# Weight-stationary products of a decoder trunk: three 256-column matmuls per k tile in place of one of 512 and one of 256

**Trace summary.** How to read it: one execution, slowest core, us unless ns; L and a number is a source line. 1 busy time by engine, 2 the same in 40 slices (tenths; PEclk the granted TensorE clock), 3 DMA queues, 4 the chain that set the end, 5 groups by cost and what they waited for, 6 DMA issues and landing times.

```text
span 2407.1 us, 30065 instructions
## 1 busy us (share of the span) xinstructions
PE 2387.4 (99%) x12555; PEld 2054.4 (85%) x12555; DVE 1496.4 (62%) x2073; ACT 1122.7 (47%) x1561; POOL 25.4 (1%) x60
## 2 busy tenths in 40 slices
PE   8999999999999999999999999999999999999998
PEld 7988888888888888888889888888888888888886
DVE  5676666667556555566686765666764665565566
ACT  4544454455345344344455454444543443443443
POOL 2000000000000000000000000000000000000001
PEclk9999999999999999999999999999999999999999
DMA  8655555646655655555556545556465556555553
GB/s 284 230 182 163 170 166 167 238 152 234 209 193 187 194 184 193 194 184 198 197 172 207 178 158 180 170 191 209 148 239 192 192 192 193 191 190 189 190 189 117
DMA packets 230040, 457.98 MB, mean 190 GB/s; under 512 B 7488, under 2 KB 12912, under 8 KB 228752
## 3 DMA queue, kind: packets, MB, share of 16 engines
q1 hardware_dynamic: 228288, 444.91, 56.2%
q0 software_dynamic: 1616, 11.14, 1.2%
HBM read 452.35 MB, written 3.67 MB: 189 GB/s over the span
## 4 chain that ended last, share of the span: by engine, by line
PE 97%; DVE 1%; DMA 1%; ACT 1%; SPq 0%; issue 0%; DVEq 0%; ACTq 0%
PE pw L516 32%; PE pw L519 16%; PE pw L531 15%; PE pw L532 15%; PE pw L533 15%; PE pa L620 1%; PE pa L696 1%; DMA gains<-in_idx_k_norm_b_dram 1%; PE pa L617 1%; PE pa L587 0%; DMA raw<-in_w_in_dram 0%; PE pa L704 0%; ACT w_hi L848 0%; PE pw L556 0%; PE pa L674 0%; SPq L380 0%
## 5 line engine op out<-in xcount | busy, mean ns | idle before, releaser
L1109 DVE TENSOR_TENSOR w_lo<-raw,w_hi 128x1024 fp32r<-128x1024 f32 (+1 forms) x804 | 971.5, 1225 | 636.1 <-ACT w_hi L848 628.7
L848 ACT ACTIVATE w_hi<-raw 128x1024 fp32r<-128x1024 f32 (+2 forms) x820 | 847.4, 1046 | 962.8 <-PE pw L533 513.5
L516 PE MATMUL pw<-act_a,w_hi 128*128 128x512 f32 (+1 forms) x3456 | 1067.6, 390 | 2.0 <-DVE w_lo L1109 1.0
L519 PEld LDWEIGHTS pw<-act_a,w_lo 128*128 128x128 f32 x3456 | 646.4, 188 | 130.5
L519 PE MATMUL pw<-act_a,w_lo 128*128 128x256 f32 (+1 forms) x3456 | 671.8, 276 | 0.0
L516 PEld LDWEIGHTS pw<-act_a,w_hi 128*128 128x128 f32 x3456 | 528.4, 189 | 5.0 <-DVE ikw L1272 1.5
L531 PE MATMUL pw<-w_hi,act_b 128*128 128x512 f32 x1216 | 474.3, 390 | 0.1
L533 PE MATMUL pw<-w_hi,act_b 128*128 128x512 f32 x1216 | 473.2, 389 | 0.0
L532 PE MATMUL pw<-w_lo,act_b 128*128 128x512 f32 x1216 | 473.2, 389 | 0.0
L531 PEld LDWEIGHTS pw<-w_hi,act_b 128*128 128x128 f32 x1216 | 228.2, 188 | 48.0 <-DVE act_b L1406 0.9
L533 PEld LDWEIGHTS pw<-w_hi,act_b 128*128 128x128 f32 x1216 | 228.2, 188 | 47.5
(11 more groups left out here) (178 smaller groups left out, 1147.6 us busy)
## 6 DMA issues: line engine op xcount, KB each, us to landing
raw<-in_w_up_dram SPq DMA_DIRECT2D x128, 1024.0 KB, 5.3
raw<-in_w_down_dram SPq DMA_DIRECT2D x128, 1024.0 KB, 5.2
raw<-in_w_in_dram SPq DMA_DIRECT2D x124, 1024.0 KB, 5.2
raw<-in_w_out_dram SPq DMA_DIRECT2D x32, 1024.0 KB, 5.1
work<-in_ln_g_dram POOLq DMA_DIRECT2D x4, 1024.0 KB, 6.1
work<-in_ln_b_dram POOLq DMA_DIRECT2D x4, 1024.0 KB, 8.3
raw<-in_w_in_dram SPq DMA_DIRECT2D x7, 512.0 KB, 10.0
raw<-in_w_in_dram SPq DMA_DIRECT2D x8, 288.0 KB, 3.0
```

Of the source, the lines that this page charges most:

```text
L516: nc.tensor.matmul(both, hi[:, i, cols], act_a[:, k, :, FROM[c]:SEQ], start=(k == 0), stop=False)
L519: last = nc.tensor.matmul(pw[:, b, n_tok:2 * n_tok], lo[:, i, cols], act_a[:, k, 0, FROM[c]:SEQ], start=False, stop=(k == KT - 1))
L848: nc.scalar.activation(unit_hi(c, u)[:, i:PAIR, :], raw[:, PAIR * u + i:PAIR * (u + 1), 0:WIDTH[c]], ACT.Copy) \
L1109: V.tensor_tensor(unit_lo(c, u)[:, i:PAIR, :], raw[:, PAIR * u + i:PAIR * (u + 1), 0:WIDTH[c]], unit_hi(c, u)[:, i:PAIR, :].bitcast(F32), ...
```

**Starting point.**

| | value |
|---|---|
| median of 3 executions | 2406.94 us (2406.66 to 2409.99) |
| span of the profiled execution | 2407.1 us |
| PE busy | 2387.4 us (99%), 12555 matmuls |
| weight loads (PEld) busy | 2054.4 us (85%) |
| VectorE (DVE) busy | 1496.4 us (62%) |
| ScalarE (ACT) busy | 1122.7 us (47%) |
| granted TensorE clock | full in all 40 slices of the span |

**Computes.**

```python
def hybrid_mixer(x, w_in, w_out, ...):
    h = x @ w_in                      # 2048 x 8848: queries, keys, values of the heads, index queries
    aq, ak, av, bq, bk, bv, cq, ck, cv, iq, ik, iw = jnp.split(h, SPLIT_POINTS, axis=-1)
    ...
    return mixed @ w_out

for l in range(DEPTH):
    m = hybrid_mixer(x, w_in[l], w_out[l], ...)
    x = layer_norm(ALPHA * x + m, ln1_g[l], ln1_b[l])
    hdn = jnp.square(jax.nn.relu(x @ w_up[l]))          # 2048 x 8192
    x = layer_norm(ALPHA * x + hdn @ w_down[l], ln2_g[l], ln2_b[l])
```

**Modification.** Feature chunks other than the index queries issue three matmuls of 256 columns for each k tile and bank, all into the first half of the bank. The former form is kept, as `index_unit`, for index queries alone. ScalarE alone takes the finished products of the mixer (`take_turned`), where it copied a half and VectorE added. In the MLP, ScalarE writes relu of the product to `half` (`relu_hidden`), and VectorE multiplies it by the product in PSUM, where it added two halves and then took the squared relu in a second pass. The counts that waits use follow (`HALVED` in place of `FEATS` and `UPS_BEFORE`).

```diff
@@ -118,8 +118,7 @@
             used[b] += 1
         if kind == "token":
             order = order[TT:] + order[:TT]
-    FEATS = [sum(k == "feature" for k in KIND[:c]) for c in range(ALL)]
-    UPS_BEFORE = [sum(KIND[d] == "feature" and d % NC >= MLP0 for d in range(c)) for c in range(ALL)]
+    HALVED = [sum(FROM[d] > 0 or (KIND[d] == "feature" and d % NC >= MLP0) for d in range(c)) for c in range(ALL)]

     HID_L = QUARTERS * KT - (HC - TT)
     N_SOFT = (G - 1) * TT
@@ -245,7 +244,6 @@
         mix_ready = sem("mix_ready")
         rows_relu = sem("rows_relu")
         ht_ps = sem("ht_ps")
-        hid_ready = sem("hid_ready")
         b_hi = sem("b_hi")
         b_ready = sem("b_ready")
         kidx_var = sem("kidx_var")
@@ -503,6 +501,26 @@
             def feature_unit(c, u):

                 hi, lo = unit_hi(c, u), unit_lo(c, u)
+                pe.wait_ge(lo_ready, c * UNITS + u + 1)
+                for n, b in enumerate(BANKS[c]):
+                    if u == 0:
+
+                        wait_bank(c, b)
+                    cols = slice(n * P, (n + 1) * P)
+                    for i in range(PAIR):
+                        k = PAIR * u + i
+                        x_hi, x_lo = act_a[:, k, 0, :], act_a[:, k, 1, :]
+                        nc.tensor.matmul(pw[:, b, 0:SEQ], hi[:, i, cols], x_hi, start=(k == 0), stop=False)
+                        nc.tensor.matmul(pw[:, b, 0:SEQ], hi[:, i, cols], x_lo, start=False, stop=False)
+                        last = nc.tensor.matmul(pw[:, b, 0:SEQ], lo[:, i, cols], x_hi, start=False, stop=(k == KT - 1))
+                    if u == UNITS - 1:
+                        last.then_inc(bank_full[b], 1)
+                if u < UNITS - 1:
+                    last.then_inc(unit_free, 1)
+
+            def index_unit(c, u):
+
+                hi, lo = unit_hi(c, u), unit_lo(c, u)
                 n_tok = SEQ - FROM[c]
                 pe.wait_ge(lo_ready, c * UNITS + u + 1)
                 for n, b in enumerate(BANKS[c]):
@@ -747,7 +765,9 @@
                         if lc == OUT0 and u % 2 == 0:

                             pe.wait_ge(mix_ready, TT * G * layer + u + 2)
-                        if KIND[c] == "feature":
+                        if FROM[c] > 0:
+                            index_unit(c, u)
+                        elif KIND[c] == "feature":
                             feature_unit(c, u)
                         elif c == 0 and u == 0:
                             pe.wait_ge(first_k_lo, 1)
@@ -855,11 +875,21 @@
                     n_tok = SEQ - FROM[c]
                     nc.scalar.activation(half[:, n, FROM[c]:SEQ], pw[:, b, n_tok:2 * n_tok], ACT.Copy).then_inc(half_copied, 1)

+            def take_turned(c, dst):
+                for n, b in enumerate(BANKS[c]):
+                    act.wait_ge(bank_full[b], USES[c][b] + 1)
+                    nc.scalar.activation(dst[:, n, :], pw[:, b, 0:SEQ], ACT.Copy).then_inc(bank_free[b], 1)
+
+            def relu_hidden(c):
+                for n, b in enumerate(BANKS[c]):
+                    act.wait_ge(bank_full[b], USES[c][b] + 1)
+                    nc.scalar.activation(half[:, n, :], pw[:, b, 0:SEQ], ACT.Relu).then_inc(half_copied, 1)
+
             def hidden_hi(c):

                 k0 = HC * ((c % NC - MLP0) % Q_CHUNKS)
-                for n in range(HC):
-                    act.wait_ge(hid_ready, HC * UPS_BEFORE[c] + n + 1)
+                for n, b in enumerate(BANKS[c]):
+                    act.wait_ge(bank_free[b], USES[c][b] + 1)
                     nc.scalar.activation(act_b[:, k0 + n, 0, :], hidden[:, n, :], ACT.Copy).then_inc(b_hi, 1)

             def turned_hidden_hi(layer, t):
@@ -1028,8 +1058,11 @@
                         continue
                     for u in range(UNITS):
                         split_hi(c, u)
-                        if u == AHEAD - 1 and lc > 0 and KIND[c - 1] == "feature":
-                            copy_halves(c - 1)
+                        if u == AHEAD - 1 and lc > 0:
+                            if FROM[c - 1] > 0:
+                                copy_halves(c - 1)
+                            elif KIND[c - 1] == "feature":
+                                take_turned(c - 1, k_t if lc - 1 in KCH else q_t)
                         if (lc, u) == (IKW + 1, 4):
                             act.wait_ge(kidx_var, layer + 1)
                             power(seed[:, 0:TT], seed_ln[:, 0:TT], mv[:, :, 1], 1.0).then_inc(kidx_seed, 1)
@@ -1083,7 +1116,7 @@
                         if j == 1 and u >= UNITS - TT:
                             turned_hidden_hi(layer, u - (UNITS - TT))
                         if u == AHEAD - 1 and KIND[c - 1] == "feature":
-                            copy_halves(c - 1)
+                            relu_hidden(c - 1)
                             hidden_hi(c - 1)

             for layer in range(DEPTH):
@@ -1116,7 +1149,7 @@
             def add_halves(c, dst):
                 for n, b in enumerate(BANKS[c]):

-                    dve.wait_ge(half_copied, HC * FEATS[c] + n + 1)
+                    dve.wait_ge(half_copied, HC * HALVED[c] + n + 1)
                     V.tensor_tensor(dst[:, n, FROM[c]:SEQ], pw[:, b, 0:SEQ - FROM[c]], half[:, n, FROM[c]:SEQ], ALU.add) \
                         .then_inc(bank_free[b], 1)

@@ -1130,11 +1163,8 @@
                 k0 = HC * ((c % NC - MLP0) % Q_CHUNKS)
                 layer, quarter = c // NC, (c % NC - MLP0) // Q_CHUNKS
                 for n, b in enumerate(BANKS[c]):
-                    dve.wait_ge(half_copied, HC * FEATS[c] + n + 1)
-                    V.tensor_tensor(hidden[:, n, :], pw[:, b, 0:SEQ], half[:, n, :], ALU.add).then_inc(bank_free[b], 1)
-                    dve.wait_ge(bank_free[b], USES[c][b] + 1)
-                    V.scalar_tensor_tensor(out=hidden[:, n, :], in0=hidden[:, n, :], scalar=0.0, in1=hidden[:, n, :],
-                                           op0=ALU.max, op1=ALU.mult).then_inc(hid_ready, 1)
+                    dve.wait_ge(half_copied, HC * HALVED[c] + n + 1)
+                    V.tensor_tensor(hidden[:, n, :], pw[:, b, 0:SEQ], half[:, n, :], ALU.mult).then_inc(bank_free[b], 1)
                 for n in range(HC):
                     k = k0 + n
                     dve.wait_ge(b_hi, hidden_count(layer, quarter, k))
@@ -1510,8 +1540,10 @@
                         if u == AHEAD - 1 and lc > 0:
                             if lc - 1 == IKW:
                                 take_ikw(c - 1)
-                            elif KIND[c - 1] == "feature":
-                                add_halves(c - 1, k_t if lc - 1 in KCH else q_t)
+                            elif FROM[c - 1] > 0:
+                                add_halves(c - 1, q_t)
+                            elif KIND[c - 1] != "token":
+                                pass
                             elif lc - 1 < OUT0:
                                 for t in range(TT):
                                     take_values(c - 1, t)
```

**Outcome.** The kernel now needs 1.4% more time.

The changed kernel takes 2443.11 us (2442.64 to 2444.89) against 2407.88 us before: a ratio of 1.0143 with a 95% interval of 1.0130 to 1.0155. It is 35 us slower.

The account below looks back on a forecast made before the run. TensorE was taken to bound the kernel (chain 97% PE). 2944 pairs x -0.0035 us gave -10 us, with sooner-free banks counted as nothing: 2398 us, 8 times in 10 between 2386 and 2428.

Parts of the forecast that it names:

- That TensorE sets the end: Where the change acts, TensorE bounds the kernel (chain 97% PE), so its time per k tile and bank is what counts.
- That the drains count for nothing: ScalarE drains the mixer's banks alone and banks come free a little sooner, but PE hardly waits for them: counted as nothing.
- The price of a short step: Per tile, three short steps take 0.345 us against 0.348 to 0.350; over 2944 pairs of full width, -10 us.
- That a load just fits under a short matmul: Consecutive weight loads with a short matmul ahead stand about 0.11 us apart, so short steps already run at that spacing.
- The way to the other side: Unbroken short matmuls leave loads no long one to catch up under: 0.120 us each, 35 us added, about 2442 us; slower: 0.26.

**Why the prediction was wrong.**

The change made the kernel slower, 2443.11 us against 2407.88, because it issues three matmuls with three weight loads for a tile (one k tile of one bank) in which two had sufficed, and each of these matmuls costs about 13 ns beyond its columns (12 to 16 ns in all six widths measured from 256 to 512). In streams of one width, in a program without the decoder, a 512-column matmul took 0.2267 us and one of 256 columns 0.1198. The 256 further columns cost 0.1069 us, one cycle of 2.4 GHz each; at that rate 512 columns are 0.2133 and 256 are 0.1067, and both widths are 13 ns above. Three short ones are 0.36 us; the pair of a long and a short was 0.3485, 2 ns more than the sum of the two streams' prices; and 2944 tiles x 0.0115 us are 34 us. PE's busy time rose by 34.9 us.

**That TensorE sets the end: right.** The chain was 97% PE before and after, and the loss grew in proportion: with the 512-column matmul cut in two in the MLP's 1920 tiles alone it was 22.7 us, or 11.8 ns for a tile, and in all 2944 tiles 35.1 us, 11.9 ns for a tile.

**That the drains count for nothing: right.** A version of the kernel before with only the 512-column matmul cut in two, which keeps both half banks, the additions and the second pass on VectorE, took 2443.51 us, the same as the full change. VectorE's busy time fell by 70 us and the end did not move.

**The price of a short step: this term of the sum failed.** I forecast 2398 us from 3 x 0.115 = 0.345 us for a tile, where 0.115 us was the distance between starts of the two short matmuls that stood between long ones. After the change it measured 0.120. Five nanoseconds times 8832 matmuls are 44 us, more than the whole effect and all but 1 us of the 45 us between forecast and measurement. The step read was not the price: in a program of such groups alone, two long and two short matmuls, the start distances were 0.232, 0.234, 0.114 and 0.116 us, while in pure streams they were 0.2267 and 0.1198. Part of what a short one costs shows up in the long ones' distances. The sum of the group, 0.697 us for two tiles, is sound; its division between the widths is not. The trace of the kernel before also has stretches of 512-column matmuls alone, in the token chunks:

```profile
599.63 0.39 PE L532 MATMUL pw<-w_lo,act_b 128*128 128x512 f32 x1
...
603.94 0.39 PE L533 MATMUL pw<-w_hi,act_b 128*128 128x512 f32 x1
```

From the first of these rows to the last are 19 steps, of 0.227 us each. Against that the pair's 0.3485 leaves 0.1215 us for the short one, and three of those give 0.3645 us: 47 us slower instead of 10 us faster, too much, but with the right sign. That one comparison would have turned the forecast around.

**That a load just fits under a short matmul: right, and not enough.** I took it that the step would therefore be the load's 0.11 us. A matmul of 224 or 192 columns does step at the load's pace: the changed kernel with these widths in all k tiles but the first, which leaves out part of the sum, took 2374.21 and 2373.62 us, the same for both, and pure streams of them stepped by 0.1117 and 0.1114 us. That this floor is the load's is shown by 128 columns behind loads of half the weight columns, which stepped by about 0.060 us. But 256 columns and their 13 ns are longer than that, so the matmul sets the step, and there is no slack left for a faster step.

**The way to the other side: its size was right, its cause was not.** The rival said that in an unbroken run of short matmuls the loads no longer catch up under a long one, so that a short step costs 0.120 us, 35 us in all and 2442 us, and the measurement fell on it. The reason does not hold: behind full loads the step goes on falling to 0.111 us when the columns do, and the 512-column stream carries the same 13 ns. Loads can run ahead under a long matmul, but that gains nothing over a whole group: in groups 384/384/192/192 a short one followed another after 0.09 us, and the group still took 0.572 us, where the streams of one width sum to 0.570. The number itself was luck: 0.120 was 0.235 - 0.115, the difference of two distances inside the mix, both of them off; by the prices of pure streams 256 further columns cost 0.107 us. This way had the smaller chance of the two although both came from the same rounded rows, and the text itself said that the term was less certain than its size; a range to 2428 us was narrower than that sentence allowed.

The Trainium skill, page "TensorE: Matmul & The Clock Gate", section "Back-to-back issue gap", gives columns / 2.4 + 2.5 ns as the gap of an isolated matmul at full clock, and says that for short ones this counts too little, because the loads are not in it. The streams here, of float32r matmuls with a load each, show 13 ns in place of 2.5. An estimate by that formula alone is 0.325 us for the pair and 0.3275 for three short ones, 7 us in all, so the change would have looked nearly free. The Trainium skill, same page, section "LDWEIGHTS (loading the stationary operand)", has columns / 1.2, 107 ns for 128 columns; the floor measured here, 0.111 us, is 4 ns above it.

What the 13 ns consist of is not settled. They might belong to the matmul or to its load, since every matmul here has one. Repeating the same weights did not lower them (0.120 us). Loads of 96, 64 and 32 weight columns lowered the 256-column step to 0.1159, 0.1134 and 0.1150 us but raised the 512-column one from 0.2267 to 0.2300, 0.2298 and 0.2316 us, so neither a constant nor a fixed part of the load's columns describes both.

**What to carry to other kernels.**

Where TensorE is on the path all the time, price a change by the number of matmuls as well as by the columns, and take each width's price from a stretch of that width alone, or take whole periods and never the distances inside a mix. A few nanoseconds for a matmul, times thousands of them, is the whole effect: when the rows are rounded to 10 ns, average over a long stretch before choosing the sign. Work saved on engines that are not on the path, here 70 us on VectorE, does not pay for a third matmul.

**What the runs showed of the hardware that was not expected.**

- The order of the same matmuls changes their sum. A 512 and a 256 together took 0.3534 us in turn, 0.3485 in groups of two, 0.3509 in groups of four and 0.349 in groups of eight. In the kernel, 512 and 256 columns in turn took 2418.40 us against 2408.43 for groups of two, 10 us more. Why the sum does not go steadily with the length of the groups is open.
- A step inside a mix can be shorter than the floor of 0.111 us that holds in streams of one width: in groups 384/384/192/192 the second short matmul starts 0.09 us after the first, but the group takes 0.572 us, no less than the 0.570 of pure streams.
- A repeated load of the same weights is as dear as a new one: 0.120 us a step in both streams.
- In a program that issues streams of matmuls alone, without a pause between them, the granted clock fell in a stream of 64-column matmuls, which came behind streams of 192 and 128 columns; it was full again within the 256-column stream that followed from 123.56 us on. Stretches of that program (us, then busy us and count of PE, PEld, ACT and POOL, granted clock, DMA share, GB/s):

```profile
107.00:113.00 6.00, 6.00 (x56) 6.00 (x56) 0.00 (x0) 0.00 (x0) 1.00 0.01 3
113.60:118.00 4.40, 4.40 (x40) 4.40 (x40) 0.00 (x0) 0.00 (x0) 0.95 0.00 0
118.00:123.00 5.00, 5.00 (x25) 5.00 (x25) 0.00 (x0) 0.00 (x0) 0.50 0.00 0
123.60:128.00 4.40, 4.40 (x22) 4.40 (x23) 0.00 (x0) 0.00 (x0) 0.52 0.01 4
128.00:133.00 5.00, 5.00 (x44) 5.00 (x43) 0.00 (x0) 0.00 (x0) 1.00 0.00 0
```

The granted clock is 1.00, then 0.95 in the first part of the 64-column stream and 0.50 in the rest, the lower of the two levels, 1.2 GHz. It stays there (0.52) for the first 4.4 us of the 256-column stream and is 1.00 from 128 us on. PE is shown busy in all five stretches. The means of these two streams, 0.156 us for 64 columns and 0.150 for 256, are therefore not prices at full clock and are not used. In the kernels with 224 and 192 columns the clock stayed full in all slices of the page.
